# Unread TensorE products ahead of each projected block in the first stage of a two-layer diffusion trunk

### Which function is being tuned?

```
for layer in (0, 1):                       # x: 2048 latent tokens, xc: 256 context tokens, width 1024
    h, hc = rms_norm(x)*(1+scale)+shift, the same for xc
    layer 0:  cq, ckv, kr, qn, kn, vn = split(h @ w_in)
              q   = rms_norm(rms_norm(cq) @ w_uq)     # 8 heads of 64+32, rope on the 32
              k,v = from rms_norm(ckv) @ w_ukv and kr # the same normalization and rope
              o   = [dense attention(q, k, v) | 2-D neighbourhood attention(qn, kn, vn)] @ w_out
    layer 1:  o   = [windowed grouped attention | differential attention] @ w_out
    x = x + g1*o
    x = x + g2*(silu(m @ w_gate) * (m @ w_up)) @ w_down,  m = modulate(rms_norm(x))
```

### Which lines change?

In phase P0a, once the block's bank is free and before the block's other waits, TensorE runs one to four products of 512 columns, all with a block of ones and the constant matrices. They write the bank that the block is about to take, with `start=True`, and nobody reads them; the block's own first product starts the bank anew. The number depends on the kind of block.

```diff
+IDLE = {'cq': 4, 'ckv': 2, 'kr': 2, 'qr': 2, 'qn': 2, 'kn': 2, 'v': 1}
@@ project(st, it)
             b = PR[st]['q'][it][0]
             sl = slot_of(st, c)
             fill((b,), q)
+            for _ in range(IDLE.get(kind, 0) if st == 'P0a' else 0):
+                e.matmul(pb[b], mt('one'), mats[:, 0:512], start=True, stop=True)
             if kind in ('cq', 'ckv', 'kr'):
```

### What does the profiler show before the change?

One profiled execution on the slowest core, in us unless ns is written; L12 is line 12 of the kernel. 1 busy time (PEld: TensorE's weight loads), 2 busy tenths in 40 slices (PEclk: granted clock), 3 DMA queues, 4 the chain that ended last, 5 costly groups with the idle time before them and its releaser, 6 DMA issues.

```text
span 2959.9 us, 39207 instructions; the slowest of 8 cores (2947.5 to 2959.9 us)
## 1 busy us (share of the span) xinstructions
PE 2512.1 (85%) x12046; PEld 1029.0 (35%) x12046; DVE 932.0 (31%) x1382; ACT 1445.5 (49%) x2039; POOL 557.3 (19%) x628
## 2 busy tenths in 40 slices
PE   2666878887977779899999997779898888999999
PEld 1212323333422224474444443222323233444444
DVE  1556333333244442132212365331222122211111
ACT  2565667776765542122212476778686764110110
POOL 3444421100011144011102244200011014100000
PEclk9777888888977789999999999669999999999999
DMA  7323962312142139411115210600011116811010
GB/s 145 106 62 54 135 97 43 43 15 94 60 100 72 71 99 191 109 58 44 66 41 109 91 44 1 121 1 1 29 43 40 40 65 117 161 65 60 16 54 29
DMA packets 146914, 206.68 MB, mean 70 GB/s; under 512 B 10784, under 2 KB 95776, under 8 KB 146720
## 3 DMA queue, kind: packets, MB, share of 16 engines
q0 software_dynamic: 55440, 73.92, 16.7%
q1 hardware_dynamic: 91280, 130.26, 13.7%
HBM read 221.66 MB, written 54.00 MB: 93 GB/s over the span
## 4 chain that ended last, share of the span: by engine, by line
PE 68%; DVE 9%; issue 8%; ACT 6%; POOL 4%; DMA 4%; POOLq 0%; another core or an unknown queue 0%; DVEq 0%; ACTq 0%; SPq 0%
PE ps L828 21%; PE ps L839 11%; PE ps L772 11%; PE ps L744 9%; PE ps L716 4%; PE ps L775 4%; DVE arena L1215 4%; PE ps L631 3%; DMA arena<-ada 2%; ACT arena L935 2%; POOL arena L1397 2%; POOL arena L1380 2%; PE ps L609 1%; PE ps L634 1%; DVE arena L1231 1%
## 5 line engine op out<-in xcount | busy, mean ns | idle before, releaser
L935 ACT ACTIVATE arena<-ps 128x1024 bf16<-128x1024 f32 (+5 forms) x856 | 761.2, 929 | 400.5 <-PE ps L744 395.9
L828 PE MATMUL ps<-arena 128*128 128x512 bf16 (+1 forms) x3168 | 651.0, 368 | 9.6 <-DMA arena<-h_n 4.2
L772 PE MATMUL ps<-arena 128*128 128x512 bf16 (+5 forms) x1712 | 535.3, 399 | 58.5 <-DVE arena L1199 22.5
L744 PE MATMUL ps<-arena 64*128 64x512 bf16 (+7 forms) x1712 | 423.1, 405 | 152.0 <-DVE mod L1175 52.1
L828 PEld LDWEIGHTS ps<-arena 128*128 128x128 bf16 x3168 | 310.0, 98 | 348.5 <-issue 13.8
L1055 ACT ACTIVATE arena<-ps 128x512 bf16<-128x512 f32 (+1 forms) x198 | 113.4, 573 | 619.4 <-PE ps L828 612.1
L1420 POOL TENSOR_SCALAR arena<-arena,mod 128x512 bf16<-128x512 f32 (+1 forms) x112 | 173.0, 1559 | 1199.1 <-DVE arena L1272 1199.1
L839 PE MATMUL ps<-arena 128*128 128x512 bf16 (+1 forms) x1584 | 325.9, 368 | 10.8 <-DMA arena<-wd 10.8
L1347 DVE TENSOR_TENSOR arena<-ps,arena 128x512 bf16<-128x512 f32 (+1 forms) x198 | 130.9, 662 | 494.6 <-PE ps L828 470.2
L744 PEld LDWEIGHTS ps<-arena 64*128 64x128 bf16 (+1 forms) x1712 | 109.4, 98 | 503.7 <-issue 494.1
L1260 DVE SCALAR_TENSOR_TENSOR arena<-ps,mod,arena 128x512 f32<-128x512 f32 (+1 forms) x144 | 100.5, 719 | 434.1 <-PE ps L839 276.2
(11 more groups left out here) (121 smaller groups left out, 1831.0 us busy)
## 6 DMA issues: line engine op xcount, KB each, us to landing
arena<-ada POOLq DMA_DIRECT2D x160, 128.0 KB, 5.1
h_n<-arena SPq DMA_DIRECT2D x16, 1024.0 KB, 5.3
arena<-h_n SPq DMA_DIRECT2D x16, 1024.0 KB, 6.8
x_mid<-arena SPq DMA_DIRECT2D x32, 512.0 KB, 2.8
arena<-x_mid SPq DMA_DIRECT2D x8, 2048.0 KB, 10.1
arena<-wd POOLq DMA_DIRECT2D x44, 256.0 KB, 56.2
arena<-wg POOLq DMA_DIRECT2D x48, 192.0 KB, 20.4
arena<-wu POOLq DMA_DIRECT2D x48, 192.0 KB, 25.8
```

What stands on the lines that cost most here:

```text
L744: ins = e.matmul(pb[b + j][:, 0:hi - lo], lhs, rhs, start=True, stop=True)
L772: ins = e.matmul(pb[B + j][:, lo:hi], lhs, P[:, j, 0:hi - lo], start=(i == 0), stop=last)
L828: ins = e.matmul(pb[b][:, 0:N], m[w][gi][:, k, fo:fo + 128], h[:, k, 0:N], start=(k == 0), stop=(k == 7))
L935: e.activation(m['PT'][PTS[key]][:, :, 0:hi - lo], pair[SLOT[key]][:, :, 0:hi - lo], AF.Exp, scale=96 ** -0.5 if kind == 'mla' else 0.125) ...
```

### How long did it take before?

| what | value |
|---|---|
| time before, median of 3 | 2963.21 us |
| the profiled execution: its time, its span | 2961.43 us, 2959.9 us |
| TensorE busy, products | 2512.1 us (85%), 12046 |
| ScalarE, VectorE, GpSimd busy | 49%, 31%, 19% |
| mean granted TensorE clock, slowest core | 0.911 of full |
| chain that ended last | TensorE 68%, VectorE 9%, no visible wait 8%, ScalarE 6%, GpSimd 4%, DMA 4% |

### What did the forecast say?

No engine was taken as full in the projection stage; a chain through GpSimd and TensorE sets 48.2 us rounds. Per round +2.3 and -4.6, taken as about -1.5, over five rounds -8 us: 2956 us, range 2940 to 2974.

### What happened to the run time?

Run time stayed within half a per cent, up by 0.31%.

| | before | with the change |
|---|---|---|
| median, all runs on this chip | 2964.9 us | 2974.38 us |
| ratio to before, 95% interval | | 1.0031 [1.0019, 1.0043] |
| profiled execution: time, span | 2961.43, 2959.9 us | 2970.45, 2968.9 us |
| mean granted clock, slowest core | 0.911 | 0.923 |
| products in a span | 12046 | 12224 |

What follows compares the result with a forecast made beforehand.

Steps and rivals of the forecast that it cites:

- The added term: Projection stage, on the chain: products between front blocks, 1.8 us, and in the second keys, 1.1 less waiting; +2.3 us per round.
- 23 products of a chunk would run inside waits: 23 of each chunk's 36 products, 5.1 us, in query part, first keys, before first front block, fall into TensorE's 6.25 us wait.
- The refund: Per round -4.6 us: first front block and norm's product may each run 1.8 us shorter, work between them some 1 us less.
- with the idle stretch filled: Ahead of the first front block: early products fill TensorE's 6.25 us wait, so later products may run at 0.223 us each.
- strongest way to the other side: Early products do not hold the clock through the wait; nothing refunded, 2.3 to 5 us a round added, about 2980 us.

### Why was the prediction wrong?

The forecast was 2956 us, 8 us faster by its sum, in a range of 2940 to 2974. The kernel took 2974.38 us, a ratio of 1.0031 [1.0019, 1.0043] to before. The direction was wrong.

Below, a front is the four front projections of a chunk, the norm products are the eight that sum the squares of a chunk's input, and the tail is the time from the last front to the next phase. The stage is the time from the first norm product to the first score product of the next phase, as a mean of eight cores; it was 239.2 us before and 246.6 with the change.

**The main cause of the slowdown is eight of the 36 unread products per chunk, those between the four front projections.** They stand where TensorE waits for nothing and where the chain that ended last passes. With the change, a front of a long chunk takes 11.6 to 12.1 us instead of 9.5 to 9.9; five fronts are 10.3 us longer. With these eight taken out and the other 28 left in, the kernel is back at the time before (1.0001 [0.9986, 1.0016], stage 239.7 us against 239.2). With only these eight it is slower by as much as with all (1.0033 [1.002, 1.0045], stage 250.3 us).

**The added term was about right.** The prediction counted 2.3 us per round (once per chunk) on the chain that ended last, 1.8 of it in the front and half a microsecond in the later key blocks, 11.5 us over five rounds. Measured were 10.3 us in the fronts, 2.1 each, and next to nothing in the keys: from the ends of the fronts to the next norm products it is 0.2 us more in sum. That 23 products of a chunk would run inside waits was right in effect too: all 28 outside the front alone moved the stage by 0.5 us.

**The refund failed.** The prediction gave back up to 4.6 us per round, and 3.8 in its final estimate (the 2.3 added and the net gain of 1.5 that it forecast): the first front block and the norm products each 1.8 us shorter at the higher clock, and some 1 us in the work between them. Over five rounds 3.8 us would be 19 us. Measured were about 3.5 us in the whole stage, in the norm products (14.0 to 12.3 us) and in the tail (39.0 to 37.2 us). The first front block gave nothing. With the change it took 3.57 us in every long chunk but one on one core (3.17), eight products of 0.446 us; on the slowest core the granted clock over such a block was 0.50, the 1.2 GHz level, and over the later blocks of the same front, at 0.22 us a product, it was 1.00, the 2.4 GHz level.

**The step that failed is "with the idle stretch filled".** The prediction added the lengths of the 23 early products, 5.1 us, and set them against the one idle stretch of 6.25 us in which TensorE waits for GpSimd ahead of the first front block. But TensorE runs each product as soon as its bank is free. So 19 of them ran ahead of the stretch, and the last four right at its beginning. In the trace after, these four take 1.02 us; then TensorE idles 4.05 us until GpSimd releases the block, and in that idle the granted clock falls from 1.00 to 0.50. The stretch shrank from 9.1 us to 6.4 ahead of the first long chunk and from 5.7 to 6.2 us to 3.2 to 4.05 ahead of the others, and the block began at the lower clock as before. The prediction named this as its strongest way to the other side, at about 2980 us, and not as the likeliest case.

**That the idle stretch holds the clock down is shown, not only argued.** With the products between the front projections left out and the burst of unread products ahead of the first block lengthened from 4 to 16 (28 in one chunk), the idle before the block fell to 1.25 us or nothing, and the block took 1.89 us in all four long chunks on all cores. The stage fell to 230.7 us, and the kernel took 2953.39 us, 0.9963 [0.9951, 0.9976] of before. So the forecast mechanism exists and is worth 9 us of the stage here, 239.7 us with the short burst against 230.7 with the long one; the change put its products where they do not drive it.

The Trainium skill, TensorE: Matmul & The Clock Gate, section "HAM oscillation — how this bites in real kernels", says of a kernel whose groups of products are separated by long waits for data that the clock is put back in each wait, so that each group begins slow again. The trace agrees: with the change the first block of a long chunk took 3.57 us behind its idle stretch (3.17 in one), and 1.89 when the burst had been drawn out to the front.

**A burst can also return all that it wins.** With the products between the front projections left out and twelve unread products put ahead of each long chunk's norm products, these fell from 3.25 us on average to 1.89, 5.4 us in sum, and the stage stayed at 239.8 us against 239.7 without the twelve. The burst outlasted the wait for the squares by about as much: the stretches from the ends of the fronts to the norm products grew by 5.9 us in sum.

The clock is no measure of success either. With the change the slowest core's granted clock was 0.923 against 0.911, with a longer time.

### What carries over to other kernels?

A product that only keeps the clock up pays where TensorE waits, and costs its full length where it does not: sort such products by the row of what comes next, idle stretch or none, before adding them up. A sum of filler set against a sum of idle time is not enough; ask when each runs, and how long the engine still idles after the last one. Lengthen the burst until the idle before the slow block is almost gone, and stop short of the moment at which the wait ends.

### What did the runs show that was not expected?

- The two halves of the change do not add: the products between the front projections alone cost 11.1 us of the stage, the others alone 0.5, both together 7.4. Where the 4 us lie is seen, half of it in the fronts (10.3 us longer with both, 10.9 and 1.5 alone), the rest in the norm products (12.3 us with both, against 14.3 and 13.0) and in the tail (37.2 us against 39.2 and 38.0). The cause stays open.
- With the products between the front projections left out and the other 28 per chunk left in, the fronts of the long chunks took 9.8 to 10.5 us, where the kernel before took 9.5 to 9.9 with the same products in them. The traces show where this lies: the clock rose later in the front. In a long front, 10.6 products on average were still at the lower clock's pace (0.35 us or more from start to start), against 8.8 before; at 0.21 us each and four fronts that is the 1.5 us. Why it rose later there was not tried.
